# Query matmuls of the next head interleaved with the expert slots of a head's first tile

## The diff under test

In heads 1 to 6 the sixteen query matmuls of the next head stand one behind each of the sixteen slots of tile 0, half 0 behind slots 0 to 7 and half 1 behind slots 8 to 15. ScalarE copies the two halves to SBUF during tile 1, behind its pairs 0 and 4, where it had copied them behind pair 3 of tiles 0 and 1. Head 0 keeps its blocks and its copies; head 7 makes no query.

```diff
@@ weigh (ScalarE)
                         pair(h, t, q)
-                        if q == (7 if first else 3) and more and t < 2:
+                        opening = isinstance(h, int) and h == 0
+                        if opening and q == (7 if first else 3) and more and t < 2:
                             copy_query(h + 1, t)
+                        if not opening and more and t == 1 and q in (0, 4):
+                            copy_query(h + 1, q // 4)
@@ TensorE
+            def query_step(h, half, k):
+                if half == 0 and k == 0:
+                    pe.wait_ge(wpq_in, 16 * h + 16)
+                if k == 0:
+                    pe.wait_ge(query_evac, 2 * h - 1 + half)
+                last = mm(ps[:, 4 + half], wpq[:, k, half * P:(half + 1) * P], h2T[:, k],
+                          start=(k == 0), stop=(k == KD - 1), skip_group_check=True)
+                if k == KD - 1:
+                    last.then_inc(query_done, 1)
+
             def expert_head(h, more):
-                if more:
-                    query(h + 1, 0)
-                expert_sums(h, 0)
-                if more:
-                    query(h + 1, 1)
+                for s in range(TOPK):
+                    expert_sums(h, 0, s, s + 1)
+                    if more:
+                        query_step(h + 1, s // KD, s % KD)
                 expert_sums(h, 1)
                 if more:
                     key_scores(h + 1)
```

## The computation

```python
def one_block(xb):
    qry = (xb @ w_peer_q).reshape(P, PEER_HEADS, PEER_DKEY)
    s1 = jnp.einsum('phd,nd->phn', qry[..., :half], sub_keys_1)
    s2 = jnp.einsum('phd,nd->phn', qry[..., half:], sub_keys_2)
    v1, i1 = lax.top_k(s1, PEER_TOPK)
    v2, i2 = lax.top_k(s2, PEER_TOPK)
    ...                                   # 16 x 16 candidates, the best 16 of them
    gates = jax.nn.softmax(top_s, axis=-1)
    u = expert_u[eidx]
    a = jnp.einsum('phkd,pd->phk', u, xb)
    w = gates * jax.nn.gelu(a, approximate=False)
    return jnp.einsum('phk,phkd->pd', w, expert_v[eidx])
```

## The kernel as it stood

| | us |
|---|---|
| median of 3 runs | 1684.73 |
| lowest and highest | 1683.07, 1684.93 |
| span of the profiled execution | 1681.0 |

### Profiler output for the unedited kernel

The page is one execution under the profiler, slowest core; times in us unless marked ns, Lnnn a source line. Parts: engine busy times, 40 slices in busy tenths (PEclk is TensorE's granted clock), DMA queues, the critical chain, the costliest instruction groups (busy, mean ns, idle before and its releaser), DMA issues.

```text
span 1681.0 us, 16653 instructions
## 1 busy us (share of the span) xinstructions
PE 1385.7 (82%) x3800; PEld 630.0 (37%) x3800; DVE 1177.7 (70%) x2595; ACT 579.6 (34%) x1682; POOL 691.2 (41%) x579
## 2 busy tenths in 40 slices
PE   6998999899878877887788878877887788777775
PEld 3674356544323333333233333332333233323222
DVE  6898562575777677667766776677767677777755
ACT  4435422333333333333333333333333333333443
POOL 1533200123444445444544554445445545444441
PEclk9999999999999999999999999999999999999999
DMA  8960020377999999999999999999999999999995
GB/s 344 368 231 25 1 88 13 120 305 297 426 427 413 427 427 426 400 423 427 422 382 411 426 425 390 420 427 417 390 423 427 419 386 400 427 427 426 409 426 243
DMA packets 83521, 593.15 MB, mean 353 GB/s; under 512 B 9408, under 2 KB 9664, under 8 KB 13408
## 3 DMA queue, kind: packets, MB, share of 16 engines
q0 software_dynamic: 74880, 545.29, 78.0%
q1 hardware_dynamic: 8544, 46.92, 7.3%
HBM read 590.08 MB, written 2.10 MB: 352 GB/s over the span
## 4 chain that ended last, share of the span: by engine, by line
DMA 41%; PE 31%; DVE 12%; issue 9%; ACT 5%; POOL 1%; POOLq 0%; DVEq 0%; ACTq 0%; SPq 0%
DMA arena<-in_uv,arena 41%; PE ps L1040 16%; PE ps L1022 4%; DVE arena L1402 3%; DVE arena L1095 3%; PE ps L972 2%; PE ps L728 2%; ACT arena L648 1%; POOL arena L425 1%; PE ps L833 1%; PE ps L841 1%; PE ps L832 1%; PE ps L993 1%; ACT arena L636 1%; ACT arena L641 1%
## 5 line engine op out<-in xcount | busy, mean ns | idle before, releaser
L1040 PE MATMUL ps<-arena 128*128 128x512 f32 x2048 | 951.1, 611 | 248.9 <-ACT arena L648 248.9
L425 POOL DMA_INDIRECT arena<-in_uv,arena x512 | 622.0, 1215 | 845.9 <-PE ps L1040 643.2
L1402 DVE CUSTOM_DVE_ANT_0 arena<-arena 128x1024 f32<-128x1024 f32 x512 | 626.6, 1227 | 320.8 <-DMA arena<-in_uv,arena 282.9
L1040 PEld LDWEIGHTS ps<-arena 128*128 128x128 f32 x2048 | 378.1, 192 | 813.9 <-issue 408.7
L636 ACT ACTIVATE arena<-arena 128x2 f32<-128x2 f32 x256 | 52.0, 203 | 843.6 <-DVE arena L1402 843.2
L648 ACT ACTIVATE arena<-arena 128x128 f32<-128x128 f32 x512 | 174.1, 387 | 3.4 <-PE ps L1040 3.3
L641 ACT ACTIVATE arena<-arena 128x1 f32<-128x1 f32 x512 | 123.0, 287 | 9.7 <-ACT arena L636 1.0
L1022 PE MATMUL ps<-arena 128*128 128x512 f32 x224 | 98.3, 592 | 0.0
L1095 DVE CUSTOM_DVE_ANT_0 arena<-arena 128x1024 f32<-128x1024 f32 x48 | 66.8, 1445 | 2.2 <-DMA arena<-in_ada 1.9
L1022 PEld LDWEIGHTS ps<-arena 128*128 128x128 f32 x224 | 42.6, 190 | 53.6 <-issue 53.6
L388 POOL TENSOR_TENSOR wlo<-arena,whi 128x1024 fp32r<-128x1024 f32 x14 | 38.1, 2722 | 52.5 <-ACT whi L474 52.3
(11 more groups left out here) (221 smaller groups left out, 1106.4 us busy)
## 6 DMA issues: line engine op xcount, KB each, us to landing
arena<-in_ada SPq DMA_DIRECT2D x16, 1024.0 KB, 6.2
arena<-in_win SPq DMA_DIRECT2D x18, 512.0 KB, 7.6
arena<-in_ada POOLq DMA_DIRECT2D x8, 1024.0 KB, 9.3
arena<-in_wpq SPq DMA_DIRECT2D x8, 1024.0 KB, 9.5
arena<-in_uv,arena POOLq DMA_INDIRECT x512, 12.2
arena<-in_wout SPq DMA_DIRECT2D x1, 4096.0 KB, 12.5
arena<-in_x SPq DMA_DIRECT2D x4, 512.0 KB, 7.9
out_y<-arena SPq DMA_DIRECT2D x4, 512.0 KB, 5.1
```

The lines of the kernel that those rows point to most:

```text
L425: g.indirect_dma_start(ring[b], None, uv_d, bass.IndirectOffsetOnAxis(ap=eidx[:, t, s:s + 1], axis=0),).then_inc(rows_in[b], 16)
L1040: last = mm(ps[:, 2 * (t % 2) + half], dg[:, s % 4], ring[(t * TOPK + s) % NB][:, D + half * 512:D + (half + 1) * 512], start=(s == 0), st ...
L1402: v.tensor_tensor_reduce(out=ring[b][:, 0:D], in0=ring[b][:, 0:D], in1=h2[:, t], scale=1.0, scalar=0.0, op0=ALU.mult, op1=ALU.add, accum_o ...
```

## Expected

Gathers at 429 GB/s set the expert stage's pace; holes of 3.5 and about 1 us per head, less 0.5 left over, gave 4 us in each of six heads, 24 us: 1661 us, range 1652 to 1670.

## Measured

About level: a run takes 0.21% more time than it did.

| | us | ratio to before, 95% interval |
|---|---|---|
| before, median of 15 | 1684.81 | |
| after, median of 15 | 1688.56 | 1.0021 [1.0014, 1.0029] |

The kernel became 0.2% slower; 1661 was predicted. The span of the profiled execution went from 1681.0 to 1686.2 us.

A forecast was written before the change was run, and what follows sets the result against it.

The forecast's parts named there:

- 24 us out of six heads: Heads 1 to 6: 4 us saved in each by spreading the query matmuls, 6 x 4 = 24 us.
- The step that failed: Start of a head: eight pairs took 42.5 us instead of 39.0, so the query block there costs 3.5 us.
- an undisturbed tile: Eight pairs of slots without a query block, 8 x 4.87 = 39.0 us, at the pace set by the gathers.
- The term of the second block: Second query block: about 1 us of hole per head, partly filled by the load of the next query weight.
- the rival of 0.5 us lost at each switch: Tile 0: 16 bubbles cost 8 us per head against some 5 saved, about 1703 us; slower was given 0.03.
- the sum: Tile 0: a pair takes PE 5.15 us against arrivals every 4.87, drifting back 2.2 us, caught up in tile 1.
- TensorE's largest delay: Tile 0: about 3 us with one step, against 5.5 behind a block; transfers in flight should cover nearly all.

## Afterwards

### Why the prediction was wrong

**What the change was worth, and why.** The prediction took 24 us out of six heads, on the ground that the query block ahead of tile 0 costs 3.5 us and the one ahead of tile 1 about 1. The blocks cost nearly nothing. With both of them cut to one matmul each, 12 us of TensorE work less per head, the kernel took 1682.79 us against 1685.35 for the kernel before measured beside it, ratio 0.9991 [0.9982, 1.0001]. No placing of the query matmuls could bring 24 us.

**The step that failed: whose delay the 3.5 us were.** The eight pairs of slots of the first tile (tile 0) of head 3 took 42.5 us; the prediction expected 8 x 4.87 = 39.0 of an undisturbed tile, and gave the rest to the query block ahead of it. Both halves of this were wrong.
- The ideal was a best pitch which no tile of heads 1 to 6 keeps in that trace. Tiles 2 and 3, which have no query matmul near them, took 40.1 us each, and tile 0 of heads 2 to 6 42.3 us on average. The loss in tile 0 was thus 42.3 - 40.1 = 2.2 us.
- The 2.2 us were not the block's. Ahead of the first dot of heads 2 to 6 VectorE stands still for 5.5 us, five times in the trace, at each jump back of its loop over the heads. Head 1, which has the same block and no such stand, took 40.1 us for tile 0 (39.8 with the blocks cut), and behind its block the DMA share was 0.99 at 390 GB/s, where head 3 had 0.67 at 236. With the blocks cut to one matmul, and the stand kept, tile 0 of heads 2 to 6 took 42.3 us as before.

TensorE waits at the start of heads 2 to 6 with or without the block. Head 3's block ran from 850.10 to 856.97 us, while VectorE's first dot began at 851.26. With the blocks cut short TensorE's first expert matmuls began 8.3 us behind the start of the last pair instead of 10.4: the block filled the wait and ran 2.1 us past it. From the third pair on this made no difference: it began 17.6 us behind the last pair's start in both kernels. The prediction saw a hole in the DMA traffic right behind a TensorE block and didn't look at what VectorE did in it, nor at a head without the stand.

The Trainium skill, on the page "Runtime: NRT & Kernel Launch", section "Instruction fetch mechanics", says that a taken branch whose target isn't in the engine's small instruction window must fetch it first, and stalls. The trace agrees in place and count (five jumps back, five waits under "issue", 5.5 us each), and with VectorE's loop written out all five are gone. Its DMA rows fit too: the queue for instructions moved two packets within each of the five stands (head 3's lasted from 845.7 to 851.3 us), and over the span 79 packets before, 61 with the loop written out. That the fetch sets the length of the stand was not tested by itself.

**The term of the second block.** The block ahead of tile 1 was put at about 1 us per head. With the first half of the query as a block ahead of tile 0 and only the second half spread, the kernel took 1685.41 us, ratio 0.9996 [0.9986, 1.0005], and tiles 0 and 1 together 84.8 us instead of 85.0. What had looked like this block's loss in tile 1 is the load of the next query weight: 42.7 us with it, 40.3 in head 6, which has the block and not the load.

**What was right.** A query matmul behind a slot does take 0.86 us and the two together 2.57 us, so nothing is lost where slot and query weights alternate: the rival of 0.5 us lost at each switch, and 1703 us, did not occur. Tile 1 does catch up (39.7 us instead of 42.7), and tiles 2 and 3, behind the later query copies, kept their 80.2 us. But the sum let tile 0 begin on time, and put TensorE's largest delay at 3 us. It begins late, and as TensorE's 2.57 us per slot exceed the 2.44 us between arrivals, the delay lasts to the tile's end: 8.3 us to the first slot, 1.9 us by which head 3's first slot and query matmul ran slower, 14 x 2.57 us to the last pair, together 46.2, where 46.3 was measured: 7.3 us over the 39.0 that the prediction took for an undisturbed tile. In head 1, which has no stand, the change won 0.9 us (162.9 to 162.0) in one trace of each kernel, where 4 were predicted.

**Why it became slower.** Taking the block away from the start of heads 2 to 6 left TensorE idle for 4.6 us there, waiting for the late dots. The granted clock then was 0.57 over the next 4 us of head 3, partly at 1.2 GHz of the 1.2 and 2.4 GHz levels, where the kernel before had 1.00, and the first slot took 3.54 us instead of 1.88 (3.4 to 3.8 in the five heads), at the head of a tile in which TensorE can't make up time. With five useless matmuls in that stretch the first slot took 1.98 us, tile 0 fell from 46.3 to 44.4, and the kernel took 1685.28 us, ratio 0.9996 [0.9987, 1.0005] against the changed kernel's 1.0021 [1.0014, 1.0029]. So the idle stretch with the slow first slot behind it is the measured slowdown, and putting the first half of the query back into it as a block removed the slowdown just as well (1685.41 us). The Trainium skill, "TensorE: Matmul & The Clock Gate", section "HAM oscillation — how this bites in real kernels", describes a kernel whose waits for DMA between groups of matmuls let each next group start at the low clock; the trace agrees for this wait of 4.6 us, which is one for ScalarE, in all of heads 2 to 6.

**The main cause, outright.** The query blocks cost next to nothing, so spreading them had nothing to save. Cutting them away was worth 2.6 us with VectorE's loop as it is (1682.79 against 1685.35 us, the interval of the ratio includes 1) and 0.7 us with that loop written out (1669.06 against 1669.77). What made tile 0 of heads 2 to 6 long was VectorE's 5.5 us stand at each loop jump: 42.3 us with it, 40.1 in head 1, which has no jump, and 41.0 with the loop written out. The 0.9 us left there aren't settled; ScalarE, too, stands still at its loop's jump, and with VectorE's stand and the blocks both gone the first slot comes 1.2 us late. Without the stand spreading changed too little to tell (1668.03 against 1669.77 us, intervals overlapping). With it, spreading left an idle start and a slow first slot, and that cost the 0.2%. Writing VectorE's loop out brought the kernel before from 1685.49 to 1669.77 us, 0.9903 [0.9888, 0.9918]; that isn't the stand alone, as tiles 2 and 3, with no jump in them, also went from 80.2 to 79.0 us. How the ring of eight buffers takes up a block of 6.87 us almost without loss was not taken further.

### What to carry to other kernels

Before a delay is given to the engine whose work fills it, look at what every other engine in the chain does in the same microseconds; a block can stand in a wait that another engine makes, and a ring of buffers can take it up even where there is none. Where one iteration lacks the suspected cause, as head 1 lacks the jump, compare it with the others first. Take the ideal of a tile from whole tiles that have no such work, not from the best pitch between two pairs. Work moved out of such a hole loses its free place and lands where the engine may have no room, and the cheapest test of the gain is the kernel with that work cut away.

### What the runs showed of the hardware

- VectorE stood still 5.5 us at each jump back of its loop over the heads, 27.6 us in all, also after the change; with its loop written out no such wait was left.
- ScalarE then showed a stand of its own at its loop's jump back, 23.6 us in five waits in the kernel before with VectorE's loop written out. With both loops kept no such wait showed, as the dots that ScalarE waits for came later still (at 853.6 us in head 3, ScalarE began at 853.68).
- How a TensorE wait acts on the clock was not regular. The first slot took 1.88 us at the full pace; behind 4.58 us of idle it took 3.54, behind 2.26 us 3.10. In the kernel with the blocks cut to one matmul the wait was 3.7 to 3.8 us in each of heads 2 to 6, with that one matmul of 1.02 us ahead of it, and the first slot took 3.67, 1.98, 3.08, 3.78 and 2.44 us.
- A DMA share of 1.00 isn't the full rate: 404 GB/s over a tile at share 1.00, and 426 over others at 1.01.
